# Moving the scatter and collect of one-hot groups one half-step later in a product-key expert layer

## The chip, the cores and the metric

The kernel runs on one core of one Trainium2 chip. The metric is the device time of one execution in microseconds (us), the median of the runs shown. The engines are TensorE (PE in the profile; its weight loads are PEld), VectorE (DVE), ScalarE (ACT), GpSimd (POOL) and SyncE (SP). Each runs its own list of instructions in order, and they meet through semaphores. A half-step, a block and a slot are units of this kernel's plan and are explained below.

## What is computed

One inference step of a one-layer decoder for 1024 prompt tokens and 64 sample tokens. A mixer (dilated attention and a gated recurrence) comes first. What matters here is the second half, a retrieval of single-neuron experts:

```python
def one(xb):
    qry = (xb @ wq).reshape(blk, PEER_HEADS, 2, PEER_DHALF)
    sc = jnp.einsum('thpd,hpkd->thpk', qry, subkeys).astype(F32)
    s1, i1 = lax.top_k(sc[:, :, 0], PEER_TOPK)
    s2, i2 = lax.top_k(sc[:, :, 1], PEER_TOPK)
    cand = (s1[..., :, None] + s2[..., None, :]).reshape(blk, PEER_HEADS, PEER_TOPK * PEER_TOPK)
    sf, ci = lax.top_k(cand, PEER_TOPK)
    e1 = jnp.take_along_axis(i1, ci // PEER_TOPK, axis=-1)
    e2 = jnp.take_along_axis(i2, ci % PEER_TOPK, axis=-1)
    eid = e1 * PEER_NKEYS + e2
    g = jax.nn.softmax(sf, axis=-1)
    ug = jnp.take(u_tab, eid, axis=0)
    vg = jnp.take(v_tab, eid, axis=0)
    act = jax.nn.gelu(jnp.einsum('td,thkd->thk', xb, ug).astype(F32))
    return jnp.einsum('thk,thkd->td', (g * act).astype(xb.dtype), vg)
```

Each token has 8 heads of 16 picks, 128 picks among 16384 experts (128 x 128 keys).

## The kernel before, in words

**Dense experts.** For the first 896 tokens (DENSE) the kernel does not gather. It computes the activation of every expert for every token, multiplies it with a gate that is zero where the token did not pick the expert, and sums over v. The experts are cut in 128 blocks of 128. For a block, TensorE's `products` (line 2893) multiplies the block's rows of u with the tokens in two spans, 512 and 384 columns wide, 24 matmuls each (line 2904). ScalarE's `gelu` (line 2482) takes each span out of PSUM. The tokens left over are handled by gathers on GpSimd (line 2447), which begin later.

**Slots.** The first 80 blocks (AHEAD) are computed while the gates are still being made. They are planned in ten slots, `BLOCKS = (6, 6, 6, 9, 9, 9, 9, 9, 9, 8)`. In slot n VectorE routes one tile of 128 tokens (`route`, line 2663, sixteen segments: the top-k searches and, last, the softmax at line 2733). From slot 3 on, the tile that was routed three slots earlier has its gates scattered. There are 112 groups of 8 tokens, 16 to a slot. A block of a slot has two half-steps, one for each span, and `groups_at(half_step)` (line 2185) says which groups belong to a half-step: one for each of the first 16 of a slot's 18 half-steps, none for the last two. Slot 9 has 8 blocks and no routing, and some of its half-steps have two groups.

**A group's way.** At the start of slot n, TensorE turns the picks of a tile (`turn_picks`, line 2908), once the routing of slot n-1 is done (`routed`), and VectorE copies them out of PSUM (`picks`, line 2612, operations at lines 2616 to 2619). Then, for each group:

- VectorE's `one_hots` (line 2638) builds two sets of one-hot vectors (lines 2648 and 2652) in one of three buffers. The group takes buffer g % 3, so it waits until group g-3 has been scattered (line 2643).
- TensorE's `scatter` (line 2917) waits for the one-hots (`hot`) and for ScalarE's copy of the group before (`evac`), since all groups share the PSUM tile `rt_psg`. It is 16 matmuls (lines 2926 and 2927).
- ScalarE's `collect` (line 2488) waits for the scatter and copies `rt_psg` to a stage buffer (line 2495). After every fourth group it starts the store of the stage to `gate_all` (line 2499).

**The order in each engine's list.** The order is written out by hand in four loops over `slot_steps()`:

- TensorE (line 2948), block eb: product of span 0; scatter of the groups of half-step 2eb-1; product of span 1; scatter of the groups of half-step 2eb.
- ScalarE (line 2515), block eb: `split(eb+2)` (line 2475, the high half of u; it waits for the load of u); collect of half-step 2eb-1; now and then `expand` or `exponent` for the routing; a wait for the store of the activations two blocks back (line 2524); the two gelus; collect of half-step 2eb.
- VectorE (line 2737), block eb: at a slot's start `picks`; `split(eb+2)` (line 2606, the low half of u, which waits for ScalarE's half); then for each half-step its one-hots and its routing segment.
- SyncE (line 2367), block eb: `load_u(eb+2)` (line 2340, waits for VectorE's split of block eb); `turn(eb+1)` (line 2344), two DMA transposes that wait for the products of block eb-1; the load of the next scores; `keep(eb-2)` (line 2358), the store of activations; and one of the window copies between tensors in HBM that are part of the outputs.

**After the slots.** The remaining 48 blocks and all second products (the sum over v, `unit`, line 2930) run in `half`, 33 calls of it. In the first call SyncE waits for the last gate stores (lines 2402 and 2403), then loads the first rows of v (line 2404) and the first gates (line 2406). Behind them on SyncE's queue stand the next loads of u and transposes. GpSimd's gathers of `ex_ug` and `ex_vg` start their stream there too.

Of the kernel before, what the change touches and what calls it, by code (L numbers as in the profile page):

```python
# [2172 lines left out]
def slot_steps():  # L2173

    for n in range(SLOTS):
        for j in range(BLOCKS[n]):
            yield n, j, sum(BLOCKS[:n]) + j
# [7 lines left out]
def groups_at(half_step):  # L2185

    if half_step < 0:
        return []
    n, j, _ = list(slot_steps())[half_step // 2]
    i, steps = 2 * j + half_step % 2, 2 * BLOCKS[n] - 2  # L2190
    return [(n - 3) * PER_TILE + q for q in range(PER_TILE) if q * steps // PER_TILE == i] if n >= 3 else []
# [21 lines left out]
def experts(pr, h_hi, h_lo, turns):  # L2213
# [39 lines left out]
    with ExitStack() as cx:  # L2253
# [28 lines left out]
        with ExitStack() as late:  # L2282
# [39 lines left out]
            def sum_bank(q, n):  # L2322

                return ps_y[(len(UNITS) * q + n) % YB][:, :]
# [146 lines left out]
            def _(act):  # L2471
# [3 lines left out]
                def split(eb, s):  # L2475
                    act.wait_ge(u_in[s], (eb - s) * 8)
                    if not (isinstance(eb, int) and eb < 3):
                        act.wait_ge(ut_in[s], (eb - s) * 16 + s * 32 - 32)
                    nc.scalar.activation(u_hi[s][:, :, :], u[s][:, :].rearrange("p (k d) -> p k d", k=KD), ACT.Copy, scale=SPLIT)\  # L2479
                        .then_inc(u_hi_done, 1)  # L2480
# [7 lines left out]
                def collect(g):  # L2488
                    if not 0 <= g < GROUPS_A:
                        return  # L2490
                    m, q = g // 4, g % 4
                    act.wait_ge(scattered, g + 1)
                    if q == 0 and m >= 2:
                        act.wait_ge(stage_stored[m % 2], m // 2 * 16)
                    nc.scalar.activation(stage[m % 2][:, :, q * BT:(q + 1) * BT], ps_g[:, :, :].rearrange("p t e -> p e t"),
                                         ACT.Copy, scale=1.0 / GSCALE).then_inc(evac, 1)
                    if q == 3:
                        act.wait_ge(evac, g + 1)
                        act.dma_start(t["gate_all"][m], stage[m % 2][:, :, :])\
                            .then_inc(stage_stored[m % 2], 16)  # L2500

                def expand(n):
                    r = rows_in(n)
                    act.wait_ge(numbers_in, n + 1)
                    for e in range(2):
                        src = ixf[0:r].rearrange("p (h e) k -> p e h k", e=2)[:, e]
                        last = nc.scalar.copy(numbers[0:r, e], src.unsqueeze(3).broadcast_to([r, HEADS, TOPK, TOPK]))
                    last.then_inc(numbers_out, 1)

                def exponent(n):  # L2510
                    r = rows_in(n)
                    act.wait_ge(exp_in, n + 1)
                    nc.scalar.activation(ex[0:r], ex[0:r], ACT.Exp).then_inc(exp_done, 1)

                for n, j, eb in slot_steps():
                    split(eb + 2, eb % 2)
                    for g in groups_at(2 * eb - 1):
                        collect(g)
                    if j == BLOCKS[n] // 2 and n <= PT:
                        expand(n)  # L2520
                    if j == 7 * BLOCKS[n] // 8 and n <= PT:
                        exponent(n)
                    if eb >= 2:
                        act.wait_ge(wa_stored[eb % 2], eb // 2 * 16)
                    gelu(eb, eb % 2)
                    for g in groups_at(2 * eb):
                        collect(g)

                def half(g1, g2, p, kept=False):
# [359 lines left out]
            @block.tensor  # L2889
            def _(pe):  # L2890
                pe.sem_inc(acted, 4)

                def products(eb, s, spans):

                    if spans[0] == 0:
                        if not (isinstance(eb, int) and eb == 0):
                            pe.wait_ge(ut_in[s], (eb - s) * 16 + s * 32)
                    for c in spans:
                        a, e = SPANS[c]
                        at = bank_of(c, s)  # L2900
                        pe.wait_ge(gelu_done, eb * 2 + c + 1)
                        for k in range(KD):
                            for j, (x, h) in enumerate(((ut_h, h_hi), (ut_h, h_lo), (ut_l, h_hi))):
                                mm = nc.tensor.matmul(ps_a[:, at:at + e - a], x[s][:, k, :], h[:, k, a:e],  # L2904
                                                      start=(k == 0 and j == 0), stop=(k == KD - 1 and j == 2))
                        mm.then_inc(acted, 1)

                def turn_picks(d):
                    pe.wait_ge(routed, d + 3)
                    if d:  # L2910
                        pe.wait_ge(pk_step, d * 2)
                    flat = gate_t[:, :, :].rearrange("p h k -> p (h k)")
                    for c, src in enumerate((e12[:, 0, :], e12[:, 1, :], flat)):
                        mm = nc.tensor.transpose(ps_p[:, c, :], src, pr.c("ident"))
                    mm.then_inc(picks_tr, 1)

                def scatter(g):
                    if not 0 <= g < GROUPS_A:
                        return
                    s = g % 3  # L2920
                    pe.wait_ge(hot, g + 1)
                    if g:
                        pe.wait_ge(evac, g)
                    for b in range(BT):
                        token = lambda x, c: x[s][:, c, b // INNER, :, b % INNER]
                        nc.tensor.matmul(ps_g[:, b, :], token(hot_e, 0), token(hot_g, 0), start=True, stop=False)
                        mm = nc.tensor.matmul(ps_g[:, b, :], token(hot_e, 0), token(hot_g, 1), start=False, stop=True)
                    mm.then_inc(scattered, 1)

                def unit(g2, n, q):  # L2930
                    pe.wait_ge(added, g2 * len(UNITS) + n + 1)
                    m, a = UNITS[n]
                    passes = [(m * P, v_hi), (m * P, v_lo), (DENSE + m * P, v_hi)]
                    mms = [(w_both[EB * q + b][:, c:c + P], v_[EB * q + b]) for b in range(EB) for c, v_ in passes]
                    for j, (w, v_) in enumerate(mms):
                        mm = nc.tensor.matmul(sum_bank(q, n), w, v_[:, a * 512:(a + 1) * 512], start=(j == 0), stop=(j == len(mms) - 1))  # L2936
                    mm.then_inc(y_done, 1)

                def fold():
                    pe.wait_ge(weighted, 3 * PAIRS)  # L2940
                    pe.wait_ge(gelu_done, KEYS * 2 + 4)
                    for a in range(0, D, 512):
                        for e in range(2):
                            mm = nc.tensor.matmul(ps_a[0:NS, a:a + 512], pr.c("ident")[:, e * NS:(e + 1) * NS],  # L2944
                                                  acc[:, PT, a:a + 512], start=(e == 0), stop=(e == 1))
                    mm.then_inc(folded, 1)

                for n, j, eb in slot_steps():
                    if j == 0 and n >= 3:
                        turn_picks(n - 3)  # L2950
                    products(eb, eb % 2, (0,))
                    for g in groups_at(2 * eb - 1):
                        scatter(g)
                    products(eb, eb % 2, (1,))
                    for g in groups_at(2 * eb):
                        scatter(g)

                def half(g1, g2, p, kept=False):
                    for b in range(EB):
                        if g1 is not None and not kept:  # L2960
                            eb = block_at(g1, b, kept)
                            products(eb, b % 2, (0, 1))
                        if g2 is not None and b == 0:
                            pe.wait_ge(w_lo_done, (g2 + 1) * EB + 2)
                            pe.wait_ge(v_lo_done, (g2 + 1) * EB + 2)
                        for n in SHARE[b] if g2 is not None else ():
                            unit(g2, n, 1 - p)
                            if g1 is None and n == 1:
                                fold()

                run(pe, half)
# [62 lines left out]
```

## Time and profile before

| | |
|---|---|
| median of 3 runs | 4253.95 us (4247.31 to 4258.95) |
| profiled execution | 4268.13 us |
| its span | 4266.4 us |
| granted TensorE clock, mean | 0.955 of full |
| TensorE busy | 3875.4 us, 91% |
| VectorE busy | 2668.1 us, 63% |
| ScalarE busy | 1186.0 us, 28% |
| GpSimd busy | 673.8 us, 16% |

The profiled execution is one run, and all durations below come from it. "Busy" is time in which an engine has an instruction under way, and matmuls overlap, so two that follow each other start closer together than one lasts. In a row of the timeline the first number is the start in us from the span's start, the second the duration; what stands in brackets is how long the engine was idle before it and what ended that.

### The profile page before, as it was taken

The numbers are of one execution on the slowest core, as the hardware profiler recorded it, in microseconds if no ns is written. First come the engines' busy times: TensorE is split into PE (matmuls) and PEld (weight loads), VectorE is DVE, ScalarE is ACT, GpSimd is POOL, SyncE is SP. The second block draws the span as 40 slices with busy tenths as digits, with TensorE's granted clock in tenths as the row PEclk, the third lists the DMA queues.
The fourth block names the chain that finished last, engine by engine and source line by source line (L and its number), as shares of the span: only waits on it lengthen the run. The fifth ranks groups of instructions, "written<-read, shape, count | busy, mean of one in ns | idle before, by whom it ended". The sixth has DMA issues, their size and how long they took to land. (4 is left out here: it accounts for less than half of the span.)

```text
span 4266.4 us, 57315 instructions
## 1 busy us (share of the span) xinstructions
PE 3875.4 (91%) x21916; PEld 2052.0 (48%) x21916; DVE 2668.1 (63%) x4848; ACT 1186.0 (28%) x1708; POOL 673.8 (16%) x544
## 2 busy tenths in 40 slices
PE   5999687699968799989999997999999999999997
PEld 3676343166633544545555553344444444444443
DVE  5133111477645500989989974877778777777665
ACT  4233111144234311333334432222222222222223
POOL 0000000233101000000000002211111144444431
PEclk8999898899888899999999998999999999999999
DMA  5232541623064312899997879999999999999993
GB/s 203 94 119 78 159 127 60 234 88 100 32 233 152 113 55 86 217 241 291 300 266 227 228 217 242 274 246 246 250 248 246 223 274 286 282 281 284 268 246 120
DMA packets 985882, 846.06 MB, mean 198 GB/s; under 512 B 755026, under 2 KB 835242, under 8 KB 978219
## 3 DMA queue, kind: packets, MB, share of 16 engines
q1 hardware_dynamic: 921540, 568.86, 52.1%
q0 software_dynamic: 60112, 215.78, 15.0%
q10 hardware_dynamic: 4032, 58.72, 3.4%
q8 instruction: 132, 2.16, 0.2%
q14 instruction: 66, 0.54, 0.0%
HBM read 620.46 MB, written 186.31 MB: 189 GB/s over the span
## 5 line engine op out<-in xcount | busy, mean ns | idle before, releaser
L2936 PE MATMUL ex_psy<-ex_vhi,ex_wboth 128*128 128x512 f16 x3584 | 1080.2, 380 | 28.0 <-DVE ex_wboth L2795 13.2
L2904 PE MATMUL ex_psa<-h_hi,ex_uth 128*128 128x512 f16 (+1 forms) x2048 | 727.4, 355 | 43.5 <-DMA ex_utl<-ex_ulo 36.0
L2904 PE MATMUL ex_psa<-h_lo,ex_uth 128*128 128x512 f16 (+1 forms) x2048 | 726.3, 355 | 0.0
L2904 PE MATMUL ex_psa<-h_hi,ex_utl 128*128 128x512 f16 (+1 forms) x2048 | 726.1, 355 | 0.0
L2936 PE MATMUL ex_psy<-ex_vlo,ex_wboth 128*128 128x512 f16 x1792 | 681.6, 380 | 0.0
L2936 PEld LDWEIGHTS ex_psy<-ex_vhi,ex_wboth 128*128 128x128 f16 x3584 | 351.6, 98 | 457.1 <-DVE ex_wboth L2795 13.6
L2447 POOL DMA_INDIRECT ex_ug<-in_peer_u_dram,ex_idxp x128 | 154.5, 1207 | 1497.7 <-DVE ex_ug L2760 1071.5
L2756 DVE TENSOR_TENSOR ex_acc<-ex_acc,ex_psy 128x512 f32<-128x512 f32 x434 | 292.7, 683 | 153.8 <-PE ex_psy L2936 153.8
L2485 ACT ACTIVATE ex_wa<-ex_psa 128x512 f32<-128x512 f32 (+1 forms) x256 | 134.7, 542 | 677.8 <-PE ex_psa L2904 520.8
L2904 PEld LDWEIGHTS ex_psa<-h_hi,ex_uth 128*128 128x128 f16 x2048 | 201.2, 98 | 228.9 <-DMA ex_utl<-ex_ulo 40.0
L2904 PEld LDWEIGHTS ex_psa<-h_hi,ex_utl 128*128 128x128 f16 x2048 | 201.3, 98 | 190.8 <-issue 6.3
L2544 ACT ACTIVATE ex_wboth<-ex_wa 128x896 f16<-128x896 f32 x128 | 121.6, 950 | 610.9 <-DVE ex_wa L2790 610.9
L2904 PEld LDWEIGHTS ex_psa<-h_lo,ex_uth 128*128 128x128 f16 x2048 | 201.3, 98 | 181.0 <-issue 4.7
L2447 POOL DMA_INDIRECT ex_vg<-in_peer_v_dram,ex_idxp x128 | 185.8, 1452 | 597.6 <-DVE ex_acc L2776 587.6
L2936 PEld LDWEIGHTS ex_psy<-ex_vlo,ex_wboth 128*128 128x128 f16 x1792 | 175.8, 98 | 209.0 <-issue 2.5
L2790 DVE SCALAR_TENSOR_TENSOR ex_wa<-ex_wa,ex_gate 128x896 f32<-128x896 f32 x128 | 139.3, 1088 | 203.8 <-ACT ex_wa L2485 164.8
L2776 DVE SCALAR_TENSOR_TENSOR ex_acc<-ex_vg,ex_weights,ex_acc 128x1024 f32<-128x1024 f32 x192 | 245.9, 1281 | 3.7 <-DVE ex_weights L2766 1.7
L594 PE MATMUL pa_ps_f<-sh_whi,h_hi 128*128 128x384 f16 (+3 forms) x576 | 196.8, 342 | 13.3 <-DVE sh_wlo L736 13.3
L2608 DVE SCALAR_TENSOR_TENSOR ex_ulo<-ex_u,ex_uhi 128x1024 f16<-128x1024 f32 x126 | 154.1, 1223 | 87.6 <-ACT ex_uhi L2479 86.0
L594 PE MATMUL pa_ps_f<-sh_wlo,h_hi 128*128 128x384 f16 (+3 forms) x576 | 196.4, 341 | 0.0
L594 PE MATMUL pa_ps_f<-sh_whi,h_lo 128*128 128x384 f16 (+3 forms) x576 | 196.3, 341 | 0.0
L2537 ACT ACTIVATE ex_vhi<-ex_v 128x1024 f16<-128x1024 f32 x128 | 133.7, 1045 | 190.8 <-PE ex_psy L2936 185.0
(388 smaller groups left out, 6124.2 us busy)
## 6 DMA issues: line engine op xcount, KB each, us to landing
ex_u<-in_peer_u_dram SPq DMA_DIRECT2D x128, 512.0 KB, 6.1
ex_v<-in_peer_v_dram SPq DMA_DIRECT2D x128, 512.0 KB, 5.6
gate_all<-rt_stage ACTq DMA_DIRECT2D x28, 2048.0 KB, 7.6
ex_gate<-gate_all SPq DMA_DIRECT2D x128, 448.0 KB
act_all<-ex_wa SPq DMA_DIRECT2D x80, 448.0 KB, 3.3
ex_wa<-act_all SPq DMA_DIRECT2D x80, 448.0 KB, 5.7
ad_w<-in_ada_w_dram SPq DMA_DIRECT2D x8, 2048.0 KB, 10.5
sh_w<-in_w_in_dram SPq DMA_DIRECT2D x10, 1024.0 KB, 8.3
```

What stands on the lines that cost most here:

```text
L594: mm = nc.tensor.matmul(ps_f[u % 2][0:rows, 0:cw], h[:, k, m * P:m * P + rows], x[s][:, k, 0:cw], start=(k == 0 and e == 0), stop=(k == KD ...
L2447: nc.gpsimd.indirect_dma_start(out=out[r][:, :], out_offset=None, in_=t[table][0], in_offset=bass.IndirectOffsetOnAxis(ap=idx[:, a + batch ...
L2485: nc.scalar.activation(wa[s][:, a:e], ps_a[:, bank_of(c, s):bank_of(c, s) + e - a], ACT.Gelu_apprx_tanh, scale=1.0 / SPLIT).then_inc(gelu_ ...
L2537: nc.scalar.activation(v_hi[k][:, :], v[s][:, :], ACT.Copy, scale=SPLIT).then_inc(v_hi_done, 1)
L2544: nc.scalar.activation(w_both[k][:, 0:DENSE], wa[s][:, :], ACT.Copy).then_inc(w_hi_done, 1)
L2608: V.scalar_tensor_tensor(u_lo[s][:, :, :].rearrange("p k d -> p (k d)"), u[s][:, :], SPLIT, u_hi[s][:, :, :].rearrange("p k d -> p (k d)") ...
L2756: V.tensor_tensor(part, part, sum_bank(q, n), ALU.add).then_inc(added, 1)
L2776: V.scalar_tensor_tensor(part, vg[r][:, :], weights[:, at, r:r + 1], part, ALU.mult, ALU.add).then_inc(weighted, 1)
L2790: V.scalar_tensor_tensor(wa[s][:, :], wa[s][:, :], WSCALE, gate[s][:, :], ALU.mult, ALU.mult).then_inc(w_done, 1)
L2904: mm = nc.tensor.matmul(ps_a[:, at:at + e - a], x[s][:, k, :], h[:, k, a:e], start=(k == 0 and j == 0), stop=(k == KD - 1 and j == 2))
L2936: mm = nc.tensor.matmul(sum_bank(q, n), w, v_[:, a * 512:(a + 1) * 512], start=(j == 0), stop=(j == len(mms) - 1))
```

## The change

In slots 3 to 9 TensorE scatters a group, and ScalarE collects it, two half-steps behind the half-step in which VectorE makes its one-hots; before it was one. VectorE's and SyncE's lists stay as they are. A slot's last group (half-step 15 of 18) was scattered between the two products of the slot's last block, and is now scattered behind the second. In slot 9 the last group moves in the same way, to behind the second product of block 79. The number of instructions is the same.

```diff
@@ ScalarE
                 for n, j, eb in slot_steps():
                     split(eb + 2, eb % 2)
-                    for g in groups_at(2 * eb - 1):
+                    for g in groups_at(2 * eb - 2):
                         collect(g)
...
                     gelu(eb, eb % 2)
-                    for g in groups_at(2 * eb):
+                    for g in groups_at(2 * eb - 1):
                         collect(g)
@@ TensorE
                     products(eb, eb % 2, (0,))
-                    for g in groups_at(2 * eb - 1):
+                    for g in groups_at(2 * eb - 2):
                         scatter(g)
                     products(eb, eb % 2, (1,))
-                    for g in groups_at(2 * eb):
+                    for g in groups_at(2 * eb - 1):
                         scatter(g)
```

## Rows read from the trace of the kernel before

**Rows 1.** The page, part 1: busy us (share of the span) and instructions.
```profile
PE 3875.4 (91%) x21916; PEld 2052.0 (48%) x21916; DVE 2668.1 (63%) x4848; ACT 1186.0 (28%) x1708; POOL 673.8 (16%) x544
```

**Rows 2.** Windows of slots 4 and 7: length, busy us by engine, clock, DMA share, GB/s.
```profile
1975.00:2078.00 103.00, 98.40 (x689) 57.39 (x687) 96.24 (x270) 40.52 (x48) 0.00 (x0) 0.98 1.04 301
...
2291.00:2392.00 101.00, 97.16 (x692) 56.79 (x690) 96.25 (x270) 40.48 (x48) 0.00 (x0) 1.00 0.78 228
```

**Rows 3.** Waits from 1874 to 2496 us: total us, times, longest.
```profile
PE rt_psg L2926 <- DVE rt_hotg L2652: 28.7, 24, 2.9
DVE rt_pk L2616 <- PE rt_psp L2914: 20.7, 7, 3.5
```

**Rows 4.** Timeline of VectorE at the end of slot 7.
```profile
2386.60 1.29 DVE L2652 TENSOR_TENSOR rt_hotg<-rt_hote,rt_pk 128x1024 f16<-128x1024 f16 x2
...
2389.70 0.29 DVE L2733 TENSOR_TENSOR rt_gatet<-rt_ex,rt_dn 128x128 f32<-128x128 f32 x1
2393.31 0.49 DVE L2616 CAST rt_pk<-rt_psp 128x128 f16<-128x128 f32 x2 [3.31 <-PE rt_psp L2914]
```

**Rows 5.** Timeline of TensorE, same place: the transposes of the picks.
```profile
2392.78 0.38 PE L2914 MATMUL rt_psp<-const,rt_e 128*128 128x128 f32 x2
```

**Rows 6.** Timeline of VectorE at the start of slot 3.
```profile
1874.62 0.49 DVE L2616 CAST rt_pk<-rt_psp 128x128 f16<-128x128 f32 x2 [0.64 <-PE rt_psp L2914]
```

**Rows 7.** Timeline of TensorE, slot 7: transposes, then products and scatter where each begins.
```profile
2291.52 0.38 PE L2914 MATMUL rt_psp<-const,rt_e 128*128 128x128 f32 x2
...
2297.03 0.33 PE L2904 MATMUL ex_psa<-h_hi,ex_uth 128*128 128x384 f16 x1
...
2300.93 0.22 PE L2926 MATMUL rt_psg<-rt_hotg,rt_hote 128*128 128x128 f16 x1
...
2301.85 0.38 PE L2904 MATMUL ex_psa<-h_hi,ex_uth 128*128 128x512 f16 x1
...
2307.03 0.22 PE L2926 MATMUL rt_psg<-rt_hotg,rt_hote 128*128 128x128 f16 x1
```

**Rows 8.** Timeline of VectorE, slots 4 to 6: splits that waited over 0.9 us.
```profile
2048.58 1.23 DVE L2608 SCALAR_TENSOR_TENSOR ex_ulo<-ex_u,ex_uhi 128x1024 f16<-128x1024 f32 x1 [0.98 <-ACT ex_uhi L2479]
...
2062.54 1.23 DVE L2608 SCALAR_TENSOR_TENSOR ex_ulo<-ex_u,ex_uhi 128x1024 f16<-128x1024 f32 x1 [1.32 <-ACT ex_uhi L2479]
...
2095.24 1.23 DVE L2608 SCALAR_TENSOR_TENSOR ex_ulo<-ex_u,ex_uhi 128x1024 f16<-128x1024 f32 x1 [3.18 <-ACT ex_uhi L2479]
...
2143.49 1.23 DVE L2608 SCALAR_TENSOR_TENSOR ex_ulo<-ex_u,ex_uhi 128x1024 f16<-128x1024 f32 x1 [1.19 <-ACT ex_uhi L2479]
...
2157.32 1.23 DVE L2608 SCALAR_TENSOR_TENSOR ex_ulo<-ex_u,ex_uhi 128x1024 f16<-128x1024 f32 x1 [1.78 <-ACT ex_uhi L2479]
...
2189.13 1.23 DVE L2608 SCALAR_TENSOR_TENSOR ex_ulo<-ex_u,ex_uhi 128x1024 f16<-128x1024 f32 x1 [1.45 <-ACT ex_uhi L2479]
...
2203.50 1.23 DVE L2608 SCALAR_TENSOR_TENSOR ex_ulo<-ex_u,ex_uhi 128x1024 f16<-128x1024 f32 x1 [2.90 <-ACT ex_uhi L2479]
```

**Rows 9.** Timeline of VectorE, slot 7: the start of the fourth group's one-hots.
```profile
2310.57 1.23 DVE L2648 TENSOR_TENSOR rt_hote<-rt_iotah,rt_pk 128x2048 f16<-128x2048 f16 x1
```

**Rows 10.** After the slots: last gate store, first load of v, landing times of gate stores.
```profile
2583.63 0.34 ACTq L2499 DMA_DIRECT2D gate_all<-rt_stage  x1
...
2593.95 0.53 SPq L2404 DMA_DIRECT2D ex_v<-in_peer_v_dram  x1
...
DMA to landing us min/median/max: 6.3/7.6/11.9
```

**Rows 11.** The chain that ended last, in order of time: start us, us, what.
```profile
2617.16 25.39 DMA ex_gate<-gate_all
```

**Rows 12.** Groups by line: collects and ScalarE's splits (busy, mean ns, idle before).
```profile
L2495 ACT ACTIVATE rt_stage<-rt_psg 128x1024 f32<-128x1024 f32 x112 | 114.7, 1024 | 233.7 <-PE rt_psg L2927 233.6
...
L2479 ACT ACTIVATE ex_uhi<-ex_u 128x1024 f16<-128x1024 f32 x126 | 132.4, 1050 | 112.6 <-DMA ex_u<-in_peer_u_dram 111.6 <-ACT rt_stage L2495 1.0
```

## The prediction

> **What bounds the kernel now.** I read the page first. TensorE is busy for 91% of the span and VectorE for 63% [rows 1], so TensorE's pace sets most of the kernel. The change lies in slots 3 to 9 of the experts block (about 1874 to 2586 us), so I asked for the windows of single slots. In slot 7 (2291 to 2392 us) TensorE is busy for 97.16 of 101 us and VectorE for 96.25 [rows 2]: here the two are level.
>
> The waits of that stretch come next. TensorE waited 28.7 us in 24 places for one-hots, and VectorE waited 20.7 us in 7 places for the transposed picks [rows 3]. The second number decides, as the end of slot 7 shows. VectorE ends the last one-hots at 2387.89 (2386.60 + 1.29) and the routing of the slot at 2389.99, then stands until 2393.31, 3.31 us, for TensorE's transposes, which began only at 2392.78 [rows 4, 5]. In between TensorE scattered that last group (0.92 us) and ran a 384-column product (3.90 us) [rows 7]: 2387.89 + 0.06 + 0.92 + 3.90 = 2392.77. So the slots turn on a loop of both engines: VectorE works from its picks to the last one-hots, TensorE needs 0.92 + 3.90 and the transposes, and VectorE starts again. Slot 3 shows the floor of that wait. There the routing ended late, the transposes followed at once, and VectorE stood for 0.64 us [rows 6].
>
> Neither engine alone fills the 101.3 us from one set of transposes to the next (2291.52 to 2392.78) [rows 5, 7]. TensorE's own work is 9 products of 5.18 and 9 of 3.90, 16 scatters of 0.92 and 0.33 of transposes [rows 7]: 81.7 + 14.7 + 0.3 = 96.8 us. VectorE's is 101.3 less its 3.31 = 98.0 us.
>
> The Trainium skill ranks engines by occupancy, and TensorE by its weight loads rather than its matmuls (Perfetto Trace Analysis, Identifying the Most-Contended Engine). Slot 7 has 56.79 us of weight loads against VectorE's 96.25 [rows 2], so by that rule the 28.7 us of TensorE's waits are not there to be had, and the trace agrees.
>
> **What the change removes.** Every scatter and collect moves one half-step later; none is added. *Inside a slot*: TensorE meets a group about 5 us later than before, longer than the waits it had, so nearly all 24 go. Alone that buys nothing, as VectorE gets no faster. *At a slot's end*: the last scatter now comes behind the last 384-column product, not before it. That product runs while VectorE still makes the last one-hots. Then it is one-hots (2387.89), scatter to about 2388.9, and the transposes wait for the routing (2389.99) and VectorE for 0.64 us, as in slot 3. The loop becomes 98.0 + 0.64 = 98.6 us, TensorE's 96.8 fit in it, and each start of slots 4 to 9 saves about 2.7 us: 20.7 - 7 x 0.64 = **16.2 us**. VectorE is the late one next. Slot 9 has no routing and is TensorE's, so I give it nothing.
>
> **Slots 4 to 6** have seven further VectorE stalls for ScalarE's split: 0.98 and 1.32 us in slot 4; 3.18, 1.19 and 1.78 in slot 5; 1.45 and 2.90 in slot 6, 12.8 us in all [rows 8]. ScalarE was late there because a load or store of SyncE's was, and SyncE issues those behind a wait for TensorE's products. TensorE will now run ahead of VectorE (by 98.6 - 96.8 = 1.8 us at a slot's end, and by the waits removed within it), so they are issued earlier. At best all 12.8 us go; at worst none do and the quicker slots press more on the DMA queues. I take half in slots 5 and 6, (6.15 + 4.35) / 2 = **5.2 us**, since their stalls are about as long as TensorE's new lead. Slot 4 moved 301 GB/s with a DMA share of 1.04, against 228 in slot 7 [rows 2], and I know no slot with more; I take it as full, giving neither its stalls nor its boundary: **-2.7 us**.
>
> The Trainium skill puts a single core's practical ceiling near 120% of 358 GB/s (Perfetto Trace Analysis, Roofline). By that, an estimate of 430 GB/s, slot 4 is not full and gives its 2.7 us and half its 2.3: the sum would be 21.6 us in place of 17.7. The highest row here is 301, so I stay with the row.
>
> **What it adds: waits for buffers.** The one-hots of group g wait for the scatter of g-3 (three buffers). That scatter now lies one half-step before them, where it lay two. With TensorE unhindered in slot 7 the closest case is the fourth group: TensorE scatters the first by 2291.52 + 0.33 + 5.18 + 3.90 + 5.18 + 0.92 = 2307.0, and VectorE starts at 2310.57 [rows 7, 9]. That is 3.5 us to spare, cost 0. The other bound is a wait in every slot, but then VectorE would have to be 3.5 us quicker than it is, and it is the late one. In slot 9, where VectorE has nothing else, such waits will appear and cost nothing. ScalarE's next split now stands behind the slot's last collect. Scatter 0.98, collect 1.02 and split 1.05 us [rows 12] end 3.1 us after the last one-hots; VectorE's routing ends 2.1 after them, and the wait of 0.64 and the picks, begun at 2393.31 and four operations long, fill the rest: cost 0, at most some tenths a slot, 2 us in all.
>
> **What it adds: the end.** The last scatter, collect and gate store now follow the last product. The store, issued at 2583.63 before, goes out about 4.0 us later (3.90 and the copy's turn behind the gelu). SyncE waits for it ahead of the first load of v, which it issued at 2593.95 [rows 10]. Stores landed in 6.3 / 7.6 / 11.9 us: at 2594.0 / 2595.3 / 2599.6 on the old scale. So v is 0.1, 1.4 or 5.7 us late. I take **1.0 us**, near the median; the ends stay for the range. Behind that wait on SyncE's queue stand the first gate load and the transposes for block 82.
>
> **Sum.** 16.2 + 5.2 - 2.7 - 1.0 = 17.7 us. The profiled execution took 4268.13 us (span 4266.4), 14 us above the median of 4253.95; I take 17.7 us off either: 4250.4 for such a profile and **4236 us** against the median. From about 2690 us on TensorE's late stage paces itself and should only shift. A measurement of this kernel tells about 0.3% (12.8 us) from no change.
>
> **The rivals.**
> A, the forecast: the boundary waits fall to 0.64 us and some of the stalls go. From 13 us (slot 4 full, no stall gone, v on time) to 16.2 + 12.8 = 29 us: 4241 to 4225. Chance 0.70.
> B, given back: the same boundary gain, but DMA is full in slots 4 to 6 and the stalls grow by what is saved. Only the starts of slots 7, 8 and 9 count, 3 x 2.7 - 1.0 = 7 us, down to 2 us with the late store: 4247, at most 4252. For it: 301 GB/s and all seven stalls sit where traffic is densest. Against: stalls start at single late loads, and slot 6's come as the traffic falls. 0.18.
> C, TensorE's pace: if all of TensorE's waits went from the time, slots 3 to 8 would take 96.8 us each: 6 x (101.3 - 96.8) + 12.8 = 40 us, 4214. Against it stands VectorE's 98.0. 0.03.
> D, slower, at the hand-over near 2590 to 2660 us: there one gate load took 25.39 us [rows 11], beside the first gathers. If the late store pushes the gate load before it behind the gathers too, such a turn is paid twice: 25.4 + 5.7 - 18.7 = +12 us, 4266. It decides if the store lands near 11.9 us and the gathers do not shift with it. Against: the gathers start behind VectorE's first dots, which wait for the same gate load. 0.06.
> E, it does not do what it says: VectorE now waits for scatters inside the slots and the boundary wait only moves there; no difference, 4254. Against: the 3.5 us to spare. 0.03.
>
> A reaches faster by over 0.3% almost throughout, and so does C; B and E are within it, D is split. Faster 0.73, same 0.22, slower 0.05. The range takes A, most of B, and stops short of C and D: 4222 to 4250.
>
> **What would show it.** VectorE's wait for the picks falls from 3.3 to about 0.65 us at the starts of slots 4 to 9, and slots 7 and 8 take 98.6 us. TensorE's waits for one-hots fall from 28.7 us to about 1 us at each slot's last scatter, and it waits about 1 us for the routing. The split stalls of slots 4 to 6 sum to 4 to 10 us, slot 4's remaining. VectorE waits for scatters in slot 9 only. SyncE issues the first v about 1 us late. The forecast is wrong if VectorE waits for scatters in slots 4 to 8, if the picks' wait stays at 3.3, if slots 5 and 6 are no shorter, or if the stretch from slot 9's end to 2690 us grows by over 5 us.

## The result, and the profile after

The changed kernel takes 4316.95 us (median of 5 runs, 4297.25 to 4342.23). The kernel before beside it takes 4253.95 (5 runs, 4246.26 to 4266.33). The ratio is 1.0147, with a 95% interval of 1.0102 to 1.0191: 63 us slower, where 18 us faster was forecast. Its profiled execution took 4342.23 us.

The page's head and part 1, to lay beside [rows 1]:

```profile
span 4340.6 us, 57315 instructions
...
PE 3897.2 (90%) x21916; PEld 2055.9 (47%) x21916; DVE 2667.6 (61%) x4848; ACT 1184.1 (27%) x1708; POOL 678.5 (16%) x544
```

The instructions are the same. TensorE is busy 22 us longer and idle 52 us longer. Now the windows of slots 4 to 8, one line each, in the columns of [rows 2]:

```profile
1980.00:2098.00 118.00, 100.33 (x695) 57.82 (x693) 96.33 (x270) 40.52 (x49) 0.00 (x0) 0.93 1.05 265
2098.00:2221.00 123.00, 103.35 (x690) 58.49 (x688) 96.30 (x270) 40.41 (x49) 0.00 (x0) 0.90 1.02 256
2221.00:2324.00 103.00, 99.04 (x694) 57.47 (x691) 95.99 (x270) 40.22 (x49) 0.00 (x0) 0.98 0.85 237
2324.00:2428.00 104.00, 97.11 (x692) 57.04 (x690) 96.46 (x271) 40.27 (x48) 0.00 (x0) 1.00 0.83 222
2428.00:2538.00 110.00, 100.23 (x696) 57.98 (x695) 96.22 (x270) 40.31 (x49) 0.00 (x0) 0.95 0.80 201
```

VectorE's work is the 96.3 us it was. Slot 4 is 15 us longer for the same bytes (265 GB/s over 118 us, 301 over 103, 31 MB either way) and with the DMA share at 1.05 against 1.04, so more traffic is not what makes it longer. The mean granted clock is lowest in slots 4, 5 and 8, where TensorE stood longest; one such place is shown below. The waits, to lay beside [rows 3], from 1876 to 2590 us, which takes in half of slot 9 (total us, times, longest):

```profile
ACT ex_wa L2485 <- DMA act_all<-ex_wa: 203.7, 32, 17.5
...
DVE ex_ulo L2608 <- ACT ex_uhi L2479: 69.9, 21, 12.1
...
PE ex_psa L2904 <- DMA ex_utl<-ex_ulo: 60.8, 18, 13.2
...
DVE rt_pk L2616 <- PE rt_psp L2914: 20.0, 7, 6.1
```

TensorE's 28.7 us of waits for one-hots have gone, as forecast. In their place stand 60.8 us in which it waits for SyncE's second transpose of u, the longest 13.2 us; before, that wait came to 1.9 us. ScalarE waits for the store of the activations 203.7 us (before 81.9). The wait for the picks has not shrunk.

In slots 3 to 8 alone (1876.1 to 2538.6 us) VectorE's waits are

```profile
DVE ex_ulo L2608 <- ACT ex_uhi L2479: 56.8, 17, 12.1
DVE rt_pk L2616 <- PE rt_psp L2914: 18.0, 6, 6.1
```

A slot without them takes 98.4 us, as the experiments show. The 72 us that the six slots have above that are nearly all here: 56.8 us of VectorE waiting for ScalarE's split, and about 16 us by which its waits for the picks exceed 0.64 us each. In the kernel before, the first of these was 13.6 us. So VectorE still paces the slots, and late transfers reach the time through it.

One case from the timeline shows how it comes about: ScalarE, SyncE's queue and TensorE around a block's start in slot 3.

```profile
1951.04 1.26 SPq L2350 DMA_TRANSPOSE ex_uth<-ex_uhi  x1
...
1951.90 1.02 ACT L2495 ACTIVATE rt_stage<-rt_psg 128x1024 f32<-128x1024 f32 x1 [0.43 <-PE rt_psg L2927]
...
1952.34 1.41 SPq L2350 DMA_TRANSPOSE ex_utl<-ex_ulo  x1
...
1952.96 0.39 ACTq L2499 DMA_DIRECT2D gate_all<-rt_stage  x1
...
1967.98 0.61 PE L2904 MATMUL ex_psa<-h_hi,ex_uth 128*128 128x512 f16 x1 [5.20 <-DMA ex_utl<-ex_ulo]
```

The second product of a block releases two things at once: SyncE's two transposes for the block after next, and, in the changed order, a collect, which for every fourth group brings the 2 MB store to `gate_all`. Here the store is issued 0.6 us after the second transpose, 1.9 us after the first. The transpose, which TensorE needs a block later, landed 15.6 us after its issue, and TensorE stood for 5.20 us. Before, the same store was issued between the two products, 2.9 us *ahead* of the transposes. Of the 24 stores issued from 1908 to 2540 us, 18 fell 0.2 to 0.7 us behind the second transpose.

It can get much worse. The store issued at 2061.49 took 25.9 us to land. TensorE waited until 2084.53 for the pair of transposes whose second was issued at 2060.88, and the *issue* of SyncE's next transpose alone took 17.38 us:

```profile
2060.88 3.88 SPq L2350 DMA_TRANSPOSE ex_utl<-ex_ulo  x1
2061.49 0.36 ACTq L2499 DMA_DIRECT2D gate_all<-rt_stage  x1
...
2070.74 17.38 SPq L2350 DMA_TRANSPOSE ex_uth<-ex_uhi  x1
...
2084.53 0.61 PE L2904 MATMUL ex_psa<-h_hi,ex_uth 128*128 128x512 f16 x1 [13.22 <-DMA ex_utl<-ex_ulo]
...
2088.16 3.29 SPq L2350 DMA_TRANSPOSE ex_utl<-ex_ulo  x1
...
2092.75 1.23 DVE L2608 SCALAR_TENSOR_TENSOR ex_ulo<-ex_u,ex_uhi 128x1024 f16<-128x1024 f32 x1 [12.10 <-ACT ex_uhi L2479]
```

The transposes were not alone in being late. The store of activations issued at 2064.81 landed at 2087.97, and the load of u issued at 2066.03 at 2091.64. ScalarE's gelu waited for the first and its split for the second, and VectorE for the split: the last row.

Windows of that place show the rest of the price. TensorE stands from 2071.3 to 2084.5 us, and its granted clock is 0.50 of full, its lower level, as it starts again:

```profile
2077.00:2082.00 5.00, 0.00 (x0) 0.00 (x0) 3.56 (x6) 0.00 (x0) 0.00 (x0) 0.50 0.92 141
2082.00:2088.00 6.00, 3.47 (x9) 1.28 (x10) 0.00 (x0) 0.01 (x1) 0.00 (x0) 0.50 1.66 297
```

Landing times in the slots (the tile's view: shortest, median, longest). The gate stores were [rows 10] before; then the second transpose of u after, which before took 3.1/4.2/9.7:

```profile
DMA to landing us min/median/max: 6.7/10.4/25.9
...
DMA to landing us min/median/max: 3.2/5.3/21.8
```

### The profile page after: what moved, and what is told of

It reads as the page before. It is cut to its first block and busy times, and to the rows that moved or that the text cites. A ratio compares the mean times of both kernels' runs of the same rounds, so it can differ in the third digit from the quotient of the medians.

```text
span 4340.6 us, 57315 instructions
## 1 busy us (share of the span) xinstructions
PE 3897.2 (90%) x21916; PEld 2055.9 (47%) x21916; DVE 2667.6 (61%) x4848; ACT 1184.1 (27%) x1708; POOL 678.5 (16%) x544
## 5 line engine op out<-in xcount | busy, mean ns | idle before, releaser
L2904 PE MATMUL ex_psa<-h_hi,ex_uth 128*128 128x512 f16 (+1 forms) x2048 | 735.4, 359 | 108.7 <-DMA ex_utl<-ex_ulo 101.4
L2447 POOL DMA_INDIRECT ex_ug<-in_peer_u_dram,ex_idxp x128 | 164.4, 1284 | 1551.9 <-DVE ex_ug L2760 1122.0
L2447 POOL DMA_INDIRECT ex_vg<-in_peer_v_dram,ex_idxp x128 | 174.1, 1360 | 591.3 <-DVE ex_acc L2776 580.1
L2790 DVE SCALAR_TENSOR_TENSOR ex_wa<-ex_wa,ex_gate 128x896 f32<-128x896 f32 x128 | 139.1, 1087 | 201.3 <-DMA ex_gate<-gate_all 114.7
L2760 DVE SCALAR_TENSOR_TENSOR ex_ug<-ex_ug,ex_xp 128x1024 f32<-128x1024 f32 x128 | 156.1, 1219 | 67.0 <-DMA ex_ug<-in_peer_u_dram,ex_idxp 66.9
## 6 DMA issues: line engine op xcount, KB each, us to landing
gate_all<-rt_stage ACTq DMA_DIRECT2D x28, 2048.0 KB, 10.5
```

Source lines behind the costliest of these rows:

```text
L2447: nc.gpsimd.indirect_dma_start(out=out[r][:, :], out_offset=None, in_=t[table][0], in_offset=bass.IndirectOffsetOnAxis(ap=idx[:, a + batch ...
L2760: V.scalar_tensor_tensor(ug[r][:, :], ug[r][:, :], 1.0, (x_s if r == 1 else x_p)[:, :], ALU.mult, ALU.mult, accum_out=dots[:, at, r:r + 1] ...
L2790: V.scalar_tensor_tensor(wa[s][:, :], wa[s][:, :], WSCALE, gate[s][:, :], ALU.mult, ALU.mult).then_inc(w_done, 1)
```

## The experiments

Theory 1 is the collision: the 2 MB store issued right beside the transposes delays them. Its rivals are that the new place of scatters and collects costs time by itself, through waits of the compute engines, and that the collision needs the window copies too. Each expectation numbers its theories and says what a number means. A slot is measured from one set of transposed picks to the next, as in the forecast; "to first unit", the hand-over, is from the end of slot 9 to the first unit of second products; "late stage" is from that unit to the end of the last.

| kernel | slots 3 to 8, each | sum | slot 9 | to first unit | late stage |
|---|---|---|---|---|---|
| before | 101.2 103.7 107.3 105.4 101.3 101.3 | 620.0 | 92.4 | 71.0 | 1588 |
| changed | 104.2 118.0 123.3 103.1 104.1 109.9 | 662.5 | 96.1 | 73.8 | 1611 |
| before, no store in slots | 101.1 101.3 102.4 101.2 101.2 101.2 | 608.5 | 90.5 | | |
| changed, no store in slots | 98.4 98.4 98.4 98.5 98.4 98.4 | 590.5 | 89.7 | | |
| before, store at block's end | 102.3 121.5 116.2 106.1 106.2 102.5 | 654.8 | 92.7 | 66.9 | 1589 |
| changed, store between gelus | 98.4 113.6 115.6 103.8 99.0 98.4 | 628.8 | 89.7 | 71.2 | 1583 |
| changed, copies at the end | 99.8 100.2 109.8 114.7 114.1 103.4 | 642.0 | 93.7 | 76.8 | 1581 |
| changed, store behind mid-block collect | 98.4 100.7 107.4 106.4 98.4 98.4 | 609.8 | 89.7 | 73.5 | 1599 |
| changed, store waits for transposes | 98.4 100.9 105.8 104.6 98.4 98.4 | 606.5 | 89.7 | 75.4 | 1589 |

**No gate store inside the slots.** In both kernels, all 28 stores are issued after the last collect. The wait for a free stage buffer is left out, so these kernels store the gates of the last two stages only. The time of the whole run is no measure either, as the stores then stand between the slots and v. Only the slots are read.

```diff
-                    if q == 0 and m >= 2:
-                        act.wait_ge(stage_stored[m % 2], m // 2 * 16)
...
-                    if q == 3:
+                    if g == GROUPS_A - 1:
                         act.wait_ge(evac, g + 1)
-                        act.dma_start(t["gate_all"][m], stage[m % 2][:, :, :])\
-                            .then_inc(stage_stored[m % 2], 16)
+                        for m in range(GROUPS_A // 4):
+                            act.dma_start(t["gate_all"][m], stage[m % 2][:, :, :])\
+                                .then_inc(stage_stored[m % 2], 16)
```

The changed kernel:

> The changed kernel, with all 28 gate stores issued after the last collect, so no gate traffic in the slots (the gates stored are then those of the last two stages only, and the time after the slots is no measure). Theory 1: slots 3 to 8 take 98.6 us each in the quiet ones (7, 8) and under 102 in the others. Theory 2: slots keep 103 to 123 us.

The kernel before:

> The kernel before with the same postponement of the 28 gate stores (same remark on what is stored). Both theories: slots 7 and 8 stay at 101.3 us, since their loop does not hang on DMA; slots 4 to 6 fall to 101.3 to 103 us if the split stalls came from the stores' traffic, and stay at 103 to 107 if they came from the window copies.

Every slot of the changed kernel takes 98.4 us, 2.8 less than before's 101.2. VectorE's waits there, from 1875 to 2560 us:

```profile
DVE ex_ulo L2607 <- ACT ex_uhi L2479: 19.5, 6, 4.3
DVE rt_hote L2647 <- PE rt_psg L2926: 12.0, 8, 3.4
DVE rt_pk L2615 <- PE rt_psp L2913: 4.5, 7, 0.6
```

The picks wait seven times 0.64 us, and scatters and splits hold VectorE up only in slot 9. The order of scatters and collects costs nothing in the slots and brings what was forecast; only with the stores does it turn round. The second transpose lands 3.2 us after its issue (median; 4.8 at most) with no store near. In the kernel before, slots 4 to 6 fell to 101.3, 102.4 and 101.2 us: their stalls, too, came with the stores.

**The kernel before, with a collision put in.** The store of a group collected in mid-block is issued only at the block's end, behind the second product; scatters and collects stay.

```diff
                     for g in groups_at(2 * eb - 1):
-                        collect(g)
+                        collect(g, True)
...
                     for g in groups_at(2 * eb):
                         collect(g)
+                    flush()
```

(`True` keeps the store back; `flush` issues it.)

> The kernel before, but a gate store collected in the middle of a block is issued at the block's end, where the changed kernel has it. Scatter and collect stay one half-step behind. Theory 1: slower than before like the changed kernel, 4285 to 4320 us, with TensorE waiting for the transposes after store blocks. Theory 2: within 5 us of 4254.

It took 4296.47 us (4292.09 to 4329.43, 4 runs), beside 4260.62 for the kernel before (13 runs); ratio 1.0107 (1.0057 to 1.0157), with slots of 654.8 us. In its slots the stores are issued from 1.9 us ahead of the second transpose to 1.2 us behind it, most often 0.4 us ahead, where the changed kernel has them 0.6 us behind: near that place, and not the same. Waits of TensorE, up to 2560 us, and the largest of VectorE in slots 3 to 8:

```profile
PE rt_psg L2940 <- DVE rt_hotg L2666: 35.1, 24, 2.9
PE ex_psa L2918 <- DMA ex_utl<-ex_ulo: 21.6, 4, 9.2
...
DVE ex_ulo L2622 <- ACT ex_uhi L2479: 48.1, 16, 8.7
```

The 24 waits for one-hots of before are still there (35.1 us, before 28.7), and waits for transposes are new. The slots grew by 34.8 us against the first profile of before, and VectorE's waits for ScalarE's split by as much, from 13.6 to 48.1 us. Nothing but the moment at which a store is issued was changed, and it costs 1.1% of the whole time, where the change cost 1.5%.

**The changed kernel, with the collision taken out.** Three ways, all with the same `pending` list. First, the store goes between the two gelus of the next block:

```diff
                     for c, (a, e) in enumerate(SPANS):
+                        if c and between:
+                            between()
...
-                    gelu(eb, eb % 2)
+                    gelu(eb, eb % 2, flush)
                     for g in groups_at(2 * eb - 1):
-                        collect(g)
+                        collect(g, eb < AHEAD - 1)
```

> The changed kernel, but a gate store whose collect ends a block is issued half a block later, between the two gelus, where the kernel before had it. Scatter and collect stay two half-steps behind. Theory 1 (collision): the change moved the 2 MB gate stores from 7.3 us after a block's start to 1.3 us after it, into SyncE's transposes, and TensorE waits for those; with the stores moved back the loss goes and the boundary gain is left: 4225 to 4250 us, picks' wait under 1 us at most slot starts. Theory 2 (the lag itself: TensorE ahead of VectorE, so that it meets late transposes whatever the stores do): stays at 4300 to 4330 us.

It took 4267.65 us (4258.62 to 4295.35, 10 runs), ratio 1.0016 (0.9988 to 1.0044). That is above the 4225 to 4250 us expected. Slots 3, 7 and 8 are at 98.4 to 99.0, but slots 4 and 5 are not. Two of the 28 stores met the transposes in full after all; at the first, the gelu ahead of the store had itself waited for a store of activations:

```profile
2035.44 1.27 SPq L2350 DMA_TRANSPOSE ex_uth<-ex_uhi  x1
2036.75 16.31 SPq L2350 DMA_TRANSPOSE ex_utl<-ex_ulo  x1
```

ScalarE issued the store at 2036.12, between the two, and the issue of the second took 16.31 us. TensorE then stood for 14.65 us, and for 12.86 us at the other. Second, the store stands behind the mid-block collect and waits for the block's first product:

```diff
+                def flush(eb):
+                    if pending:
+                        act.wait_ge(acted, eb * 2 + 5)
+                    while pending:
+                        store(pending.pop(0))
...
                     for g in groups_at(2 * eb - 2):
                         collect(g)
+                    flush(eb)
```

> The changed kernel, with a store that was collected at a block's end issued right after the collect in the middle of the next block (at a slot's start, after the first product), ahead of ScalarE's wait for the activations' store. In e1 that wait pushed two of the 28 stores onto the transposes after all (at 2036 and 2153 us), and TensorE stood 14.6 and 12.9 us there. Theory 1 (collision of the gate store with the transposes): no TensorE wait for transposes over 3 us in slots 3 to 8, slots 3, 7 and 8 at 98.4 us, 4, 5 and 6 at 99 to 106, total 4230 to 4252 us, that is 10 to 25 us under the kernel before on the same chip. Theory 2 (the lag itself meets late transposes wherever the stores are): the waits of 13 to 15 us stay and the total is 4260 to 4320.

4266.06 us (4244.58 to 4290.07, 12 runs), beside 4279.23 for the kernel before on this chip (4244.65 to 4308.78, 23 runs); ratio 0.9981 (0.9949 to 1.0013). Third, the store waits for the landed transposes as well:

```diff
                         act.wait_ge(acted, eb * 2 + 5)
+                        x = (eb + 1) % 2
+                        act.wait_ge(ut_in[x], (eb + 1 - x) * 16 + x * 32)
```

> As e5_store_after_mid_collect, and ScalarE also waits until the two transposes for the next block have landed before it issues the store. Theory 1: never a store beside transposes already under way; as e5 or up to 5 us faster, if e5 still has a collision; up to 10 us slower if ScalarE's added wait delays the gelus more than it saves. Theory 2: as e5, 4260 to 4320.

4269.84 us (4254.92 to 4289.17, 12 runs), ratio 0.9987 (0.9954 to 1.0019). Both bring the slots from 662.5 to under 610 us, below the 620.0 of before, so the collision is the slots' whole loss. Neither beats the kernel before by more than the measurement tells, and both stay above the 4230 to 4252 us expected. One reason is the hand-over to the late stage, 73.5 and 75.4 us; it is taken up below. The other is in slots 4 to 6, which take 311 to 315 us here and 316 in the first profile of before. The windows of slots 3 to 5 of the third kernel:

```profile
1875.00:1973.00 98.00, 96.72 (x690) 56.95 (x689) 95.83 (x270) 39.44 (x47) 0.00 (x0) 1.00 0.93 264
1973.00:2074.00 101.00, 97.38 (x691) 57.29 (x690) 96.01 (x270) 38.95 (x47) 0.00 (x0) 1.00 1.08 309
2074.00:2180.00 106.00, 99.76 (x692) 57.38 (x691) 96.40 (x271) 41.07 (x50) 0.00 (x0) 0.98 1.05 297
```

Its waits over slots 5 and 6 (2073 to 2284 us) include

```profile
ACT ex_uhi L2479 <- DMA ex_u<-in_peer_u_dram: 40.3, 12, 7.0
...
DVE ex_ulo L2626 <- ACT ex_uhi L2479: 13.0, 5, 4.3
```

where before ScalarE waited 17.5 us for u and VectorE 10.7 us for ScalarE. What the boundary gains there, late loads take back.

**The window copies.** All are issued at the end of SyncE's list in the changed kernel:

```diff
-                    for out, src in copies[eb:eb + 1]:
-                        sp.dma_start(out, src).then_inc(copied, 16)
-                sp.wait_ge(copied, 16 * len(copies))
...
+                for out, src in copies:
+                    sp.dma_start(out, src).then_inc(copied, 16)
+                sp.wait_ge(copied, 16 * len(copies))
```

> The changed kernel with the window copies (HBM to HBM) taken out of the slots and issued at the very end, so the total is no measure, the slots are. Theory 1a (a store beside transposes is enough): slots 3 to 6 lose what 7 and 8 lose, 102 to 105 us each, no TensorE wait over 8 us. Theory 1b (it needs the copies' traffic beside them): slots 3 to 6 at 98 to 101 us. If slots 4 and 5 stay near 118 to 123 us, neither holds.

TensorE still waited 42.7 us in 17 places for the transposes:

```profile
PE ex_psa L2904 <- DMA ex_utl<-ex_ulo: 42.7, 17, 7.7
```

So stores beside transposes make TensorE wait without the copies too, and its longest wait is the 7.7 us that theory 1a allowed, where it was 13.2 with them. The slots match neither range as a whole: 3 and 4 lie below 1a's, at 99.8 and 100.2 us, and 5 to 7 above it. Slots 6 and 7 grew by 12 and 10 us against the first profile of the changed kernel, which issues its last copy at 2228 us, early in slot 6. So slot 7 has the same instructions in both, and a single slot can move by 10 us with what came before it, or by chance; which was not followed up.

**Is the late stage part of it?** In the first profile the late stage is 23 us longer too, though nothing in it was changed. So the changed kernel was profiled again, beside timed runs:

> The changed kernel once more, for a second profile on this chip. All theories: 4295 to 4330 us. If the 23 us by which the late stage (second products) of the first profile ran longer came from the change, they return here; I expect them not to: 1583 to 1590 us for that stage, so that the slots and the hand-over carry the whole loss, 45 to 55 us.

4330.32 us (4309.35 to 4361.44, 4 runs), ratio 1.0156 (1.0091 to 1.0221). Slots summed to 644.7, the late stage took 1607 us; the expected 1583 to 1590 was wrong. Four more single profiles followed, two of each kernel:

> The kernel before, unchanged, for the spread of the late stage (from the first unit of second products to the end). The profile shown of it had 1588.3 us there; the kernels with its order of the slots had 1589.0 and 1586.9. Theory 1 with chance in the late stage (its excess over 1583 us is not the change's): this profile and its twin differ by over 10 us there, and at least one lies above 1595 us. Rival 2 (the change does something to the late stage as well): both lie at 1583 to 1592 us, and both repeats of the changed kernel above 1600. Slots 3 to 8 sum to 620 us within 6 in either.

> The kernel before, unchanged, a third profile: as its twin in this call. Chance: late stage of one of the two above 1595 us. Rival 2: both at 1583 to 1592 us.

> The changed kernel, unchanged, a third profile. Theory 1: slots 3 to 8 sum to 640 to 665 us (662.5 and 644.7 in the first two), with TensorE's waits for the transposes of u behind a 2 MB store as the extra. Chance in the late stage: it takes anything from 1583 to 1612 us. Rival 2: over 1600 us, as the first two (1611 and 1607).

> The changed kernel, unchanged, a fourth profile. Slots 3 to 8 sum to 640 to 665 us by theory 1. Late stage: below 1600 us in this one or in the third by chance, above 1600 us in both by rival 2.

| profile | span | slots 3 to 8 | slot 9 | to first unit | late stage |
|---|---|---|---|---|---|
| before, 1, 2, 3 | 4266 4249 4254 | 620 617 614 | 92 93 91 | 71 65 66 | 1588 1581 1583 |
| changed, 1 to 4 | 4341 4308 4331 4284 | 663 645 662 637 | 96 90 92 92 | 74 73 71 77 | 1611 1607 1609 1581 |

The means differ by 59.4 us in span: 34.7 in slots 3 to 8, 0.1 in slot 9, 6.3 in the hand-over to the late stage, 18.1 in the late stage, 0.2 for the rest. Slots are longer in all four, the fourth with 637.4 us a little under the 640 to 665 expected. The late stage is longer in three of four and at before's length in the fourth, so neither expectation is met as it stood: the changed kernel can have the short late stage, and before's three profiles never show the long one. From 3500 to 4220 us the list of waits has none of TensorE's for the fourth, short profile; for the third it has

```profile
PE ex_psa L2904 <- DMA ex_utl<-ex_ulo: 10.4, 3, 5.0
PE ex_psy L2936 <- DVE ex_acc L2756: 9.1, 15, 4.4
```

and a DMA share of 1.08 against 0.96 for the same 268 GB/s in that stretch. In other variants of the changed kernel the late stage took 1581 to 1601 us. Whether an earlier time in the slots sets this course or chance does is open.

## Why the prediction was wrong

**The loop of a slot: right.** "The loop becomes 98.0 + 0.64 = 98.6 us". With no store in the slots each takes 98.4 us and the picks wait for 0.64; with the stores out of the transposes' way slots 3, 7 and 8 do. The boundary gain is 2.8 us a slot against the 2.7 forecast.

**The step that failed** is "Every scatter and collect moves one half-step later; none is added", with costs only for waits of the compute engines. With every fourth collect goes the issue of a 2 MB store on ScalarE's queue. I priced it once, for the last store at the end, and not for the 27 in the slots. It moved from 2.9 us ahead of SyncE's two transposes to 0.6 us behind the second. That is worth 662.5 - 609.8 = 53 us of slots in the first profile, or 651.8 - 608.2 = 44 us between the means of four changed profiles and of the two kernels without the collision. The sum held nothing for it. The timeline before had the rows to ask what is issued within 2 us of the new place.

The Trainium skill says that DMAs started by ScalarE, SyncE and GpSimd run on the same 16 DMA engines and interleave whichever engine started them (DMA: Bandwidth & Descriptors, Issuing engines are not separate DMA queues). The trace agrees: beside ScalarE's store, SyncE's transpose landed after up to 21.8 us in place of 3.2.

**Slots 4 to 6, +5.2 and -2.7: partly wrong.** Even without the collision, VectorE's split stalls in slots 5 and 6 were 13.0 us, not half of 10.5. Slots 4 to 6 together took 311.3 and 314.5 us, against 313.4 as the mean of three profiles of before: no gain. TensorE's lead did not shorten ScalarE's waits for loads of u (40.3 us against 17.5). So once the collision is out, these slots go the way of rival B, "given back", which gave about 7 us. The two ratios, 0.9981 and 0.9987, are 6 to 8 us, inside their own uncertainty, and that they lie near B's figure is in part luck: slot 3 gave 2.8 and slot 9 about 2.5 us that B did not count, slot 6 gave none of its 2.7, and the hand-over took 6 to 8 us where B had 1.0. Slot 4 "as full" does not hold as a cause: without gate stores the same slot took 98.4 us with all its copies, and in the second and third profiles of before it took 101.3 and 101.4 us, no longer than a quiet one.

**Buffer waits and the split behind the last collect: right.** With no store in the slots VectorE waited for scatters in slot 9 only, 12.0 us, and slots of 98.4 leave no room for the others.

**Slot 9, "I give it nothing": wrong by a little.** It took 89.7 us in the quiet kernels against 91.3 to 93.1 before.

**The hand-over, -1.0: too small.** It grew by 2.8 us in the first profile, but by 6.3 us between the means, and took 73.5 and 75.4 us without the collision in the slots (67.3 is before's mean): over the 5 us named as a limit. The rows to lay beside [rows 10]:

```profile
2636.76 0.38 ACTq L2499 DMA_DIRECT2D gate_all<-rt_stage  x1
...
2637.81 5.83 SPq L2350 DMA_TRANSPOSE ex_utl<-ex_ulo  x1
...
2649.80 0.33 SPq L2404 DMA_DIRECT2D ex_v<-in_peer_v_dram  x1
```

Measured from the end of slot 9, the last store goes out 4.8 us later, near the 4.0 forecast. But it too now falls between SyncE's two transposes, and it took 13.0 us to land (12.8 to 14.2 in the seven profiles with the changed order and all other stores in place, 16.8 without the copies), where the three profiles of before have 6.3. The forecast took its landing times from all stores of before, and not from those beside a transpose. SyncE issued the first load of v 15.1 us after the end of slot 9, before 7.5. This is the same collision once more, at rival D's place and far below its price. It was not tried by itself.

**The late stage "should only shift": not so in three of four profiles**, 18 us of the mean, with the cause open.

Rival D, the only slower one, had the right sign from the wrong place. None of the five rivals held the collision.

## What to carry to other kernels

A moved instruction takes its DMA along: before pricing a reordering, list every transfer that it issues, find from the timeline what is issued within a few microseconds of the new place on all queues, and who waits for that first. Two things released by the same event meet again and again (here 18 of 24 times). A large store that nobody waits for can be moved away from the small transfers that an engine does wait for; here that gave back the 44 to 53 us. To test it, move the transfer alone in the old kernel.

## What was unexpected of the hardware

A collision can cost more than the store's own time. The second transpose landed 3.2 us after its issue when alone, and a store took 6.7 us at least in the slots; one behind the other would be 9.9 us, an estimate from these two. With a store 0.2 to 0.7 us behind it, the nine landings that the first profile has are 9.3 to 21.8 us, three of them over 15.

What seems to matter is whether the store falls into the transpose's issue, which takes 1.3 us with no store near. In all profiles together, 47 landings with the store 0.1 to 0.7 us behind the second transpose have a median of 12.1 us, and in 30 of them the transpose landed 0.2 to 0.5 us after the store itself. With the store 1.2 us behind, 11 of 13 landed in 3.2 us; the other two took 8.2 and 20.9 us, and their own issue had taken 1.85 and 3.55 us. With the store 2.9 us ahead of the pair, 53 landings have a median of 4.3 us, 10.0 at most. By these, about half a microsecond decides between landing alone and landing with the store. The offset was not varied by itself.

The store itself took 25.9 us at worst, where its median before was 7.6. The issue on the queue can be what is held up: one transpose took 17.38 us to issue, another 16.31. And TensorE's clock adds to each stop: after 13.2 us of standing still it began again at its lower level, 0.50 of full; in the slots of the first profile its busy time rose by 8.7 us for the same matmuls (688.15 against 679.44).
